# Seven half products for the branches' projections of a streaming encoder block, and another order of early loads

**Trace summary.** The page is one execution under the profiler, slowest core; times in us unless marked ns, Lnnn a source line. Parts: engine busy times, 40 slices in busy tenths (PEclk is TensorE's granted clock), DMA queues, the critical chain, the costliest instruction groups (busy, mean ns, idle before and its releaser), DMA issues.

```text
span 2365.7 us, 34043 instructions; the slowest of 8 cores (2345.2 to 2365.7 us)
## 1 busy us (share of the span) xinstructions
PE 2300.9 (97%) x10792; PEld 1044.1 (44%) x10792; DVE 1613.4 (68%) x2014; ACT 1065.5 (45%) x1355; POOL 159.9 (7%) x218
## 2 busy tenths in 40 slices
PE   5999989998999999999999999999999999999998
PEld 2444434443444444444444444444444444444443
DVE  4666246774468875788557885688756886578835
ACT  4233133332255543566445654465445554355533
POOL 2111111110000000000000010000000000000000
PEclk9999999999999999999999999999999999999999
DMA  9799988999846665455645666466654656445552
GB/s 275 119 183 204 229 173 157 195 230 217 215 151 203 198 214 191 165 189 192 222 143 171 204 196 230 148 188 198 208 175 144 203 190 226 163 152 170 167 182 81
DMA packets 127916, 441.19 MB, mean 186 GB/s; under 512 B 15224, under 2 KB 15352, under 8 KB 127744
## 3 DMA queue, kind: packets, MB, share of 16 engines
q1 hardware_dynamic: 97792, 382.56, 51.9%
q0 software_dynamic: 19152, 37.23, 11.0%
q10 hardware_dynamic: 10800, 19.23, 2.7%
HBM read 402.76 MB, written 73.44 MB: 201 GB/s over the span
## 4 chain that ended last, share of the span: by engine, by line
PE 88%; DMA 6%; DVE 2%; issue 1%; SPq 1%; ACT 1%; DVEq 0%; ACTq 0%; POOL 0%; POOLq 0%
PE ps_z L755 47%; PE ps_z L614 18%; PE ps_z L777 13%; PE ps_z L793 7%; PE ps_z L662 2%; DMA sb_g<-xT 1%; DMA sb_wreg<-ws 1%; SPq L2227 1%; DMA sb_wreg<-adaw 1%; DMA sb_wreg<-wb 1%; DMA wb<-sb_wreg 1%; DMA rec<-sb_wreg 1%; DMA rs<-sb_stat 1%; DMA sb_wreg<-rec 0%; DVE sb_t L1690 0%
## 5 line engine op out<-in xcount | busy, mean ns | idle before, releaser
L755 PE MATMUL ps_z<-sb_sreg,sb_wreg 128*128 128x512 f16 x3072 | 756.0, 379 | 0.9 <-ACT ps_z L1159 0.9
L755 PE MATMUL ps_z<-sb_hT,sb_wreg 128*128 128x512 f16 x2304 | 591.0, 379 | 4.4 <-DMA sb_wreg<-rec 2.4
L755 PEld LDWEIGHTS ps_z<-sb_sreg,sb_wreg 128*128 128x128 f16 x3072 | 299.9, 98 | 364.6 <-issue 5.7
L614 PE MATMUL ps_z<-sb_hT,sb_wreg 128*128 128x512 f16 x1856 | 407.8, 379 | 2.7 <-DVE sb_wreg L1352 1.1
L755 PEld LDWEIGHTS ps_z<-sb_hT,sb_wreg 128*128 128x128 f16 x2304 | 224.5, 98 | 279.2 <-issue 10.3
L614 PEld LDWEIGHTS ps_z<-sb_hT,sb_wreg 128*128 128x128 f16 x1856 | 181.4, 98 | 221.3 <-issue 3.6
L1202 ACT ACTIVATE sb_t<-ps_z,sb_cvec 128x1024 f32<-128x1024 f32 x144 | 160.3, 1113 | 182.6 <-PE ps_z L755 182.4
L1159 ACT ACTIVATE ps_z<-ps_z 128x512 f32<-128x512 f32 x192 | 111.8, 582 | 159.6 <-PE ps_z L755 159.2
L777 PE MATMUL ps_z<-sb_yb,sb_wreg 128*128 128x512 bf16 x768 | 181.2, 379 | 1.7 <-DVE sb_yb L1701 1.7
L793 PE MATMUL ps_z<-sb_wo,sb_mg 128*128 128x512 bf16 x768 | 181.4, 379 | 0.8 <-DVE sb_xn L1670 0.7
L777 PE MATMUL ps_z<-sb_ya,sb_wreg 128*128 128x512 bf16 x768 | 181.4, 379 | 0.0
(11 more groups left out here) (201 smaller groups left out, 2474.5 us busy)
## 6 DMA issues: line engine op xcount, KB each, us to landing
sb_wreg<-rec SPq DMA_DIRECT2D x192, 896.0 KB, 4.8
sb_xn<-x SPq DMA_DIRECT2D x60, 512.0 KB, 5.6
sb_wreg<-ws POOLq DMA_DIRECT2D x116, 256.0 KB, 10.3
y<-sb_xn SPq DMA_DIRECT2D x57, 512.0 KB, 6.5
sb_g<-xT SPq DMA_DIRECT2D x56, 512.0 KB, 6.1
sb_wreg<-wb SPq DMA_DIRECT2D x112, 256.0 KB, 3.1
sb_xt<-x SPq DMA_DIRECT2D x47, 512.0 KB, 6.3
rec<-sb_wreg ACTq DMA_DIRECT2D x56, 256.0 KB, 8.2
```

The lines of the kernel that those rows point to most:

```text
L614: ins = e.matmul(ps[:, s * 512:(s + 1) * 512], w[:, k, :], src[:, k, s * 512:(s + 1) * 512], start=(k == 0), stop=(k == 7))
L755: ins = e.matmul(ps, w[:, block, k, :], src[:, k, :], start=(new and k == 0), stop=(k == 3), skip_group_check=True)
```

**Timings so far.**

| what | value |
|---|---|
| time, median of 3 runs (lowest, highest) | 2370.9 us (2359.72, 2623.84) |
| the profiled execution: its own time | 2367.25 us |
| the profiled execution: span of its slowest core | 2365.7 us |
| PE busy, matmuls | 2300.9 us, 97% of the span, x10792 |
| DVE busy | 1613.4 us, 68% |
| ACT busy | 1065.5 us, 45% |
| moved by DMA | 441.19 MB, mean 186 GB/s |
| chain that ended last | PE 88%, DMA 6%, DVE 2% |

**Reference program.**

```python
h = rmsnorm(x, norm_g[l]) * (1.0 + scale[:, None, :]) + shift[:, None, :]
z = h @ w_in[l] + b_in[l]                       # (B, S, IN_WIDTH), 1024 -> 8192
a_v, a_g, b_B, b_C, b_v, b_g, m_a, m_b = split_cols(z)
y_a = multiscale_pool_residual(a_v, pool_w[l]) * pool_scale[l] * jax.nn.silu(a_g)
o_a = y_a @ w_out_a[l]                          # 1024 -> 1024
y_b = b_B * causal_depthwise_conv(b_C * b_v, conv_w[l], conv_b[l]) * jax.nn.silu(b_g)
o_b = y_b @ w_out_b[l]                          # 1024 -> 1024
merged = jax.nn.sigmoid(m_a) * o_a + jax.nn.sigmoid(m_b) * o_b
x = x + gate[:, None, :] * (merged @ w_o[l])
return rmsnorm(x, final_g)
```

**Modification.** In the fast passes the projections become 8 more sets in each pass, four of `o_a` and four of `o_b`, each of two chunks by seven half products, so that a pass is 40 sets of one kind; `ya` and `yb` become float16 with scales. DVE forms four sums of each of `ya` and `yb`, and in pass 1 also the weight sums of the 8 new sets. The load of a set waits for the set four before it; the columns of the next pass come through one buffer. In the first two passes tiles and rows for later are loaded further back in the merging stage, behind its weights. The core of the diff, with DVE's part of the fast pass:

```diff
     if i >= 24:
-        return ("M", i - 24)
+        q, r = divmod(i - 24, 4)
+        return (("M", 2 * q), ("a", q), ("M", 2 * q + 1), ("b", q))[r]
...
+NEXT_AT = {27: 0, 29: 1, 30: 2, 32: 3, 33: 4, 35: 5, 36: 6, 38: 7}
...
-        ya = sbt("ya", [128, 8, TP], BF16)
-        yb = sbt("yb", [128, 8, TP], BF16)
+        ya = sbt("ya", [128, 8, TP], F16)
+        yb = sbt("yb", [128, 8, TP], F16)
...
-                for k in (2 * q, 2 * q + 1):
-                    for s in range(2):
-                        ins = e.matmul(ps[:, s * 512:(s + 1) * 512], w[:, k, :], src[:, k, s * 512:(s + 1) * 512],
-                                       start=(k == 0), stop=(k == 7))
...
+                for i in range(40):
                     n, r = divmod(i, 3)
+                    p1(p, i)
+                    if ago(p, i, 2):
+                        p3(*ago(p, i, 2))
+                    if ago(p, i, 1):
+                        p4(*ago(p, i, 1))
...
+                    p6(p, i)
+                    p2(p, i)
...
+                    p7(p, i)
...
+            def three_sums(a, sums, of):
...
+                a11, a21, a22 = a[:, 0:4, 0:512], a[:, 0:4, 512:1024], a[:, 4:8, 512:1024]
+                e.tensor_tensor(out=sums[3], in0=a11, in1=a21, op=ALU.subtract).then_inc(of(3)[0], 1)
+                e.wait_ge(*of(3))
+                e.tensor_tensor(out=a21, in0=a21, in1=a22, op=ALU.add).then_inc(of(1)[0], 1)
+                e.wait_ge(*of(1))
+                e.tensor_tensor(out=sums[2], in0=a21, in1=a11, op=ALU.subtract).then_inc(of(2)[0], 1)
...
+            def complete(p, i, d, of):
...
+                    e.scalar_tensor_tensor(out=d, in0=side_bank(p, i), scalar=1.0 / Y_SCALE[kind], in1=d, op0=ALU.mult,
+                                           op1=ALU.add).then_inc(of.sem, 1)
...
+                e.scalar_tensor_tensor(out=t[:], in0=pair_of(i)[:], scalar=1.0 / Y_SCALE[side], in1=t[:], op0=ALU.mult,
+                                       op1=ALU.mult).then_inc(o_read.sem, 1)
...
+                e.tensor_tensor(out=t[:], in0=second(p, i)[:, 0:1024], in1=t[:], op=ALU.mult).then_inc(o_out.sem, 1)
...
+                y_sums(p, "a")
+                complete_ago(25)
                 tap(7, 1)
                 tap(7, 0)
...
                 b_mult(7)
                 b_branch(7)
...
+                for i in range(26, 40):
+                    complete_ago(i)
+                    branches(p, i)
+                    if i == 26:
+                        y_sum4(p, "a")
+                        y_sums(p, "b")
+                    if i == 27:
+                        y_sum4(p, "b")
                         norm_tile(p - 1, 6)
                         var_tile(p - 1, 7)
+                    if i == 28:
                         norm_tile(p - 1, 7)
+                    if p < LAST and i in NEXT_AT:
+                        scale_next(p + 1, NEXT_AT[i])
+                    if new_seq(p) and 28 <= i < 36:
+                        scale_wo(seq_of(p), i - 28)
...
+                if p == 1 and j % 2 == 0:
+                    for side in "ab":
+                        form((side, j // 2), ("o", 1, side, j), ("o", 1, side, j + 1))
...
-                    if j == 1:
+                    if p == 1 and j == 7:
+                        load_set(FP, 1)
+                    loads_for(merge_keys(p, j))
+                    if 3 <= j < (7 if p == 0 else 6):
+                        load_tile(p, j - 3)
+                    if j == 6:
                         load_rows(p + 2, 0)
-                        if p == 0:
-                            load_rows(2, 1)
-                    if j == 2:
-                        for t in range(4 if p == 0 else 3):
-                            load_tile(p, t)
-                    loads_for(merge_keys(p, j))
+                    if p == 0 and j == 7:
+                        load_rows(2, 1)
```

More of the change, by code:

```diff
@@ L167, in build_nc @@
         for i, c in enumerate(set_chunks(name)):
-            home[c] = (name, i)
-    o_place = {w: i for i, w in enumerate([w for w in order if w[0] != "z"])}
+            home[(name[0] if name[0] in "ab" else "z", c)] = (name, i)
     nc = bass.Bass("TRN2", target_bir_lowering=False, dynamic_dma_scratch_size=8192)
@@ L266, in build_nc @@
         wide = XTs + XN
-        last_tiles = XN[0:3] + [V[0], V[1], U[0], U[1], SB]
+        last_tiles = XN[0:2] + [half16(hT[(LAST + 1) % 2], i) for i in range(4)] + [G[0], SB]
         def tile_slot(p, t):
@@ L325, in build_nc @@
         tr = Ring(tuses, 2)
-        fast = [(p, i) for p in range(FP, NPASS) for i in range(32)]
+        fast = [(p, i) for p in range(FP, NPASS) for i in range(40)]
         passes = range(FP, NPASS)
@@ L371, in build_nc @@
         p3_done = signal("p3_done", fast)
-        o_keys = [(p, side, j) for p in passes for j in range(8) for side in "ab"]
-        o_done = signal("o_done", o_keys)
+        o_keys = [(p, side, q) for p in passes for q in range(4) for side in "ab"]
         halves = [(p, t, h) for p in range(FP - 1, LAST) for t in range(8) for h in range(2)]
@@ L379, in build_nc @@
         sr_out = signal("sr_out", fast)
-        c1_read = signal("c1_read", fast)
+        c1_read = signal("c1_read", [k for k in fast if SETS[k[1]][0] not in "ab"])
         gate_out = signal("gate_out", [(p, g) for p in passes for g in range(4)])
@@ L388, in build_nc @@
         o_read = signal("o_read", o_keys)
+        o_out = signal("o_out", o_keys)
         half_read = signal("half_read", halves)
-        s_out = signal("s_out", [(p, i) for p in passes for i in (1, 2, 3, 4)])
+        s_out = signal("s_out", [(p, i) for p in passes for i in (3, 1, 2, 4)])
+        sy_out = signal("sy_out", [(p, side, i) for p in passes for side in "ab" for i in (3, 1, 2, 4)])
         made = [n for g in (3, 2, 1, 0) for n in (("A", g), ("B", g))]
-        made += [("XY"[i], j) for j in range(8) for i in range(2)] + [("M", j) for j in range(8)]
+        made += [("XY"[i], j) for j in range(8) for i in range(2)]
+        made += [n for j in range(8) for n in [("M", j)] + ([("a", j // 2), ("b", j // 2)] if j % 2 == 0 else [])]
         t_out = signal("t_out", [(name, i) for name in made for i in (1, 2, 3, 4)])
@@ L430, in build_nc @@
         ct_in = dma("ct", ["in"])
[L434 to L442, removed]
+        slots_of = {k: (3, 0, 1, 2)[k[1] % 4] for k in fast}
         fill_keys = {h: ["adaw"] for h in range(16)}
@@ L604, in second @@
                 return TB
-            return T2[j % 2]
+            if kind == "a":
+                return XN[2]
+            if kind == "b":
+                return G[1]
+            return T2m[j % 3]
         def tensor(e):
@@ L628, in z_chunk @@
                 e.wait_ge(*free(key))
-                chunk(key, w_of(n), hT[p % 2])
+                chunk(key, wsl[n % NSLOT], hT[p % 2])
             def o_chunk(key, src):
@@ new lines, in tensor, with source, sum_made @@
+            lo, hi = slice(0, 512), slice(512, 1024)
+            def source(p, i):
+                kind = SETS[i][0]
+                a, sums = {"a": (ya, SY["a"]), "b": (yb, SY["b"])}.get(kind, (hT[p % 2], SH))
+                return {"11": a[:, 0:4, lo], "12": a[:, 4:8, lo], "22": a[:, 4:8, hi], "S1": a[:, 0:4, hi],
+                        "S2": sums[2], "S3": sums[3], "S4": sums[4]}
+            def sum_made(p, i, n):
+                if i == 0:
+                    e.wait_ge(*s_out((p, n)))
+                elif i in (25, 27):
+                    e.wait_ge(*sy_out((p, SETS[i][0], n)))
@@ new lines, in p1 @@
+            def p1(p, i):
+                e.wait_ge(*set_in((p, i)))
+                if ago(p, i, 2):
+                    e.wait_ge(*first_read(ago(p, i, 2)))
+                else:
+                    e.wait_ge(*evicted(zr.of(i)[-1]))
+                if i == 0:
+                    e.wait_ge(*h_out((p, 7)))
+                elif i == 25:
+                    e.wait_ge(*ya_out((p, 7)))
+                elif i == 27:
+                    e.wait_ge(*yb_out((p, 7)))
+                product(pair_of(i)[:, hi], wset[slots_of[p, i]], 1, source(p, i)["11"], True).then_inc(p1_done.sem, 1)
@@ new lines, in p6, with p2, p5 @@
+            def p6(p, i):
+                e.wait_ge(*s1_out((p, i)))
+                sum_made(p, i, 2)
+                product(pair_of(i)[:, hi], wset[slots_of[p, i]], 4, source(p, i)["S2"], False).then_inc(p6_done.sem, 1)
+            def p2(p, i):
+                product(pair_of(i)[:, lo], wset[slots_of[p, i]], 2, source(p, i)["12"], False)
+            def p5(p, i):
+                if ago(p, i, 3):
+                    e.wait_ge(*c12_out(ago(p, i, 3)))
+                else:
+                    e.wait_ge(*evicted(zr.of((2, 3, 2)[i])[-1]))
+                sum_made(p, i, 1)
+                product(side_bank(p, i), wset[slots_of[p, i]], 3, source(p, i)["S1"], True)
@@ new lines, in p7, with p4, p3 @@
+            def p7(p, i):
+                e.wait_ge(*sq_out((p, i)))
```

(184 more changed lines are left out.)

548 lines of the change are left out of this document (145 added, 403 removed).

**Outcome.** The edit cost 2.2% of the run time.

| kernel | median, us | lowest to highest | ratio to the kernel before, 95% interval |
|---|---|---|---|
| before | 2370.35 | 2359.72 to 2623.84 | 1 |
| changed | 2418.36 | 2414.59 to 2435.07 | 1.022 [1.0179, 1.0262] |

The changed kernel is slower by 48 us, although its six fast passes hold 192 matmuls less. To see where, the trace is cut at one operation that both kernels have: the first of the sums of `h`, which VectorE forms at the end of each pass for the next one (the first operation of that kind on `sb_sreg<-sb_hT`). All values are medians of the cores of the profiled execution.

What follows compares the result with a forecast made beforehand. The prediction took TensorE to set the time of the six fast passes (busy 278.13 of 278.70 us): 2370.9 - 41.7 (matmuls) - 5 (loads) + 18 (entry waits) = 2342 us, between 2320 and 2366 us.

Steps and rivals of the forecast that it cites:

- 192 matmuls less: Projections of the six fast passes: 192 of 1,536 matmuls go, at 0.217 us each, 41.7 us less.
- VectorE's additional work, put at 21 us a pass: Fast passes: half evictions 11 us plus branch sums 10 us on VectorE, with 72 us free; most hides.
- The waits at the two entries of the merging: Fast passes: TensorE waits for branch sums queued on VectorE, 2 to 4 us a pass, 18 us in six.
- the eight new sets of weight sums: Pass 1: four operations of 0.42 us each add 13 us on VectorE under a TensorE stage; counted as nothing.
- The 5 us for the new order of loads: Merging of the second pass: the load order may take back a TensorE wait of about 7 us; 5 counted.
- The strongest way to the slower side: Merging of fast passes: VectorE becomes the limit, 21 us a pass, 126 us lost, about 2450 us; slower by over 2%: 0.04.

**Why the prediction was wrong.**

The main cause of the slower time is a wait in ScalarE's queue in the fast passes. Late in a fast pass ScalarE does the last step, here called the shift, on each column of the next pass's `h`. The shift waits there for VectorE's scaling of that column, which now comes last in VectorE's list for the set, and ScalarE's copies that TensorE needs stand behind it. With the shift alone put one step later, behind the first two copies of the next set, a fast pass fell from 284.6 to 275.4 us, 9.2 us, 46 us in the five passes that prepare a next one, and the kernel's time from 1.022 to 1.0045 of the one before; the changed kernel is slower than the one before by 48 us in all. A second cause, in pass 1, is the wait for stores out of too few buffers, 14.1 us.

- That 192 matmuls less are worth 41.7 us held where TensorE went on setting the time: in the last pass, where nothing is shifted, the stretch to the end became 5.8 us shorter, where 32 matmuls are worth 6.9 us. No run shows the whole 41.7 us; with the later shift a pass was 3.0 us shorter than before.
- That VectorE's additional work, put at 21 us a pass, mostly hides behind TensorE was the step that failed. Its size was right (206.4 us busy in a pass before, 226.2 after), and most of it does hide: the engine was busy 226 of 285.6 us, and with the same list and the later shift a pass took 275.4 us. What did not hide is where the scaling stands in that list. The prediction counted durations on one engine and did not follow who waits for the last item of the list: ScalarE, in order, with TensorE's copies behind. Of 40 shifts in the fast passes 35 waited, 88.0 us in all, where none did before. TensorE stood 11.7 us in a traced pass instead of 0.6, of which 9.7 us were waits for ScalarE's copies. Putting the scaling earlier in VectorE's list, the other way to end this wait, was not tried.
- The waits at the two entries of the merging, for the sums of `ya` and `yb`, were put at 2 to 4 us a pass, 18 us in six. With these sums left out each of five passes took 2.1 us less and the last stretch 1.0 us less, 11.5 us in all (one run): right in kind, smaller in size.
- In pass 1 the eight new sets of weight sums were counted at nothing, because VectorE's 13 us for them would lie under TensorE. That was the second step that failed: they cost the most of the 18.9 us by which the first two passes became longer. It is not VectorE's time but that of the stores: three buffers, each held until a transfer of 512 KB has landed (12.1 us in the median there), and VectorE's product that frees PSUM behind the wait. With six buffers instead of three, alone, the two passes took 14.1 us less, and TensorE's waits for that product were gone on all cores. The gap that repeats is how this looks in a profile: three waits of 9.4, 6.6 and 9.0 us, one in every second step of that merging. The Trainium skill, "Perfetto Trace Analysis", section "Optimization Strategy", says that the same gap repeating on the engine that should be saturated can mean that there is no room for the next tile, by the number of buffers or their size; the trace agrees, with three buffers that results leave by.
- The 5 us for the new order of loads can't be told apart: the wait for a transfer of weights that the kernel before had in the merging of pass 1 (7.1 us on its slowest core, 0 to 7.3 us over the cores) is not there in the changed kernel, but TensorE waits for VectorE instead; with the six buffers such waits are there again, 0.6 to 13.1 us, and the first two passes took 653.2 us, against 648.4 before. So no run shows the 5 us as a gain. The old order of loads in the changed kernel was not tried, and the cause of these about 5 us more stays open.
- The strongest way to the slower side was named as VectorE becoming the limit, with 2450 us. The time did end on that side, by another way: VectorE was 79% busy and held the others by the order of its list.

With both waits taken away, a core in the middle would end at 2343.9 us by the sum of its stages, 14.8 us below the 2358.7 us of the kernel before; but the kernel's time, that of the slowest core, was measured at 1.0041 [1.0001, 1.0081] of the one before. In most runs of that kernel one pair of cores of a die had a lower mean clock and came last. In its traced execution the matmuls of that pair were slower from about 600 to 763 us, 4.38 us instead of 3.62 for 16 and 1.22 instead of 1.03 for four, with hardly a wait between them; the granted clock was 0.81 between 700 and 740 us. The other six cores show no such stretch. What sets it off, and whether the other runs have the same, stays open.

**What to carry to other kernels.**

When work is added to an engine with room, ask what comes last in its list and who waits for that: in an in-order queue, an item that waits for a slower chain (here the preparation of the next pass) belongs behind the copies that the busiest engine needs, not ahead of them. Where more results go out through a few buffers, and their producer also frees something for the bottleneck, count the buffers anew: here six in place of three took the wait away for twice as many results (four and five were not tried). Cutting both traces at one operation that they share, and comparing the stretches, told the two causes apart here before any experiment.

**What the runs showed of the hardware.**

In these traces a wait of TensorE cost more than its length. After standing 9.39, 6.55 and 9.01 us in pass 1 it took 6.19, 6.50 and 5.45 us for 16 matmuls that take 3.62 us else, 7.3 us on top of 25.0; in the window from 600 to 660 us the mean granted clock was 0.83 of 2.4 GHz, so part of it passed at the lower level of 1.2 GHz. Even after a wait of 2.50 us in a fast pass, the next 12 matmuls took 4.65 us instead of 2.92, and the 100 us around it have a granted clock of 0.98. So taking such a wait away can return more than the wait itself: on one core the waits for ScalarE's copies in a traced pass fell from 9.7 to 2.9 us with the later shift, by 6.8 us, and that pass became 9.9 us shorter (285.6 to 275.7 us).
